# A two-layer encoder step on eight cores: where ScalarE and VectorE do their weight and tap work between the attention units

## The chip, the cores and the metric

The kernel runs on one Trainium2 chip, on all 8 of its cores. Each core computes its own share of the frames, and the cores exchange nothing: they recompute the overlaps. The metric is the device time in microseconds of the slowest core. The engines of a core are TensorE (PE, with its weight loads PEld), VectorE (DVE), ScalarE (ACT), GpSimd (POOL) and SyncE (SP), which issues the weight transfers. Each engine takes its instructions in the order of its own program and waits on semaphores that others raise.

## The reference

Two layers of a streaming encoder, for one prompt of 512 frames (16 learned frames in front) and 64 frames of a running stream. Cut to what matters:

```
for each layer:
  xn = rmsnorm(x);  q, k, v, B, C, h, a, g, gates = split(xn @ w_in)
  y_attn = softmax(rotary(q) @ [rotary(k); sink]) @ v @ w_attn_out     # window of 128 frames, 16 heads, 2 kv heads
  y_sc   = (B * conv3(C * h)) @ w_sc_out
  y_cf   = silu(layernorm(conv31(a * sigmoid(g)))) @ w_cf_out
  x += (sigmoid(gate_a) * y_attn + sigmoid(gate_s) * y_sc + sigmoid(gate_c) * y_cf) @ w_o
  x += (silu(conv3(up_g)) * conv3(up_u)) @ w_down,   up = rmsnorm(x) @ w_up
y = rmsnorm(x)
```

## The kernel before, in words

Activations lie channel-major on chip, weights are streamed. A weight *panel* is 128 output channels by the whole contraction (8 tiles of 128x128), 512 KB, loaded by SyncE. There are 174 panels per layer, in an order written out by hand: head panels (GLU pair, k, v, q), the 24 short-convolution panels (`sc`, `sh`, `sb` for each of 8 tiles), then the gates and output maps (`ga`, `wa`, `gs`, `ws`, ...), `wo`, and the feed-forward panels.

The function `schedule()` makes one list, `STEPS`, and every engine's program walks over the same list, taking its own part of each step. The order of the work on an engine is the order of this list.

In layer 0 a panel is multiplied in three passes: weights and activations are split into a high and a low half, and TensorE adds high x high, high x low and low x high (L681 to L683, 24 matmuls of 258 or 260 columns per panel). ScalarE makes the high half `w_hi` (`weights_hi`, L785), VectorE the low half `w_lo` (`weights_lo`, L1027; in later stages GpSimd takes some). In a panel's step p, VectorE begins with `weights_lo(p+3)`, and ScalarE ends with `weights_hi(p+4)` (at `sh` panels it comes first); both are called `following(p)`, each engine with its own. `weights_hi(p+4)` also needs panel p to be done on TensorE, since there are four buffers. A raw weight buffer is loaded again as soon as its `w_lo` is made. Layer 1 multiplies in one pass of plain fp32 and splits nothing.

Attention is cut into *units*: 64 queries of 2 heads (or 2 queries of 8 heads) against 193, 321 or 385 keys, 34 units in layer 0 and 10 in layer 1. Four units with the same keys form a group, whose output product is made at its end. The unit steps stand among the short-convolution panels: in layer 0 the pattern is panel `sc`, two units, panel `sh`, two units, panel `sb`, one unit. In the step of unit n

- TensorE makes the scores of n (L750; they need the exp of n-2), turns the probabilities of n-2 (L761; they need `probs` of n-2), and where n-3 ended a group, makes that group's output product (L774; it needs the turned copies of n-3);
- VectorE takes the reciprocal of unit n-1's sum (L1325), then the negated maximum of n, `neg_max` (L1331); behind an output product it makes the low half of the output (L1339);
- ScalarE scales the probabilities of n-1 (L946), makes the exp of n with its sum (L956), copies the turned probabilities of n-2 (L967; at the start of a group only after the output product of the group before), and behind an output product copies it out (L977).

The short convolution's own steps are: `sc`, ScalarE copies the panel out (L841); `sh`, VectorE multiplies (L1151) and adds the state to two columns (L1154), ScalarE makes the first tap (L848); `sb`, VectorE makes two taps (L1161) and the product with the panel (L1164).

The 31 taps of the long convolution run beside all this: GpSimd takes five of the eight tiles (L605, L608), VectorE three (L1035), one or two taps behind most panels, by a table `share[p]`. All taps must be done before the layer norm's sum (L710), which follows some panels of `ws`.

Of the kernel before, what the change touches and what calls it, by code (L numbers as in the profile page):

```python
# [185 lines left out]
STEPS = schedule()  # L186
PANEL_LIST = [(s[1], s[2], s[3]) for s in STEPS if s[0] == "panel"]


# [44 lines left out]
def encoder(nc, at, weights, xt, vecs, consts, trig, masks, types, sinks, xmask, sel, kcache, vcache, ck, cv,  # L234
# [544 lines left out]
    def _(act):  # L779
# [17 lines left out]
        for step, l, a, b, *rest in STEPS:  # L797
            if step == "panel":
# [43 lines left out]
                elif a == "sh":  # L842

                    following(p)
                    act.wait_ge(*upto("short_given", (l, b)))
# [10 lines left out]
                elif a in ("ug", "uu"):  # L856
# [12 lines left out]
                    if a == "uu":  # L869
# [3 lines left out]
                        if l == 0:  # L873
                            late.append((l, b))
                if a not in ("sh", "ug", "uu"):
                    following(p)
# [57 lines left out]
            elif step == "unit":  # L934
# [5 lines left out]

                n = a - 1
                if 0 <= n < units:
                    rows, nk = rows_keys(n)
                    pr = P[0:rows, n % (LAG + 1), 0:nk]
                    act.wait_ge(*upto("inv_sum", (l, n)))
                    A.activation(pr, pr, ACT.Copy, scale=rinv[0:rows, n % 4:n % 4 + 1]).then_inc(*up("probs", (l, n)))  # L946
                n = a
                if n < units:
# [10 lines left out]
                if 0 <= n < units:  # L959
                    act.wait_ge(*upto("turned", (l, n)))  # L960
                    g = UNITS[l][n][0]
                    if UNITS[l][n][3] == 0 and g:
                        act.wait_ge(*upto("pv", (l, g - 1)))
                    elif l and n == 0:
                        act.wait_ge(*upto("pv", (l - 1, len(GROUPS[l - 1]) - 1)))
                    for dst, src in turned_copies(l, n):
                        A.activation(dst, src, ACT.Copy).then_inc(*up(*turned_out(l, n)))  # L967
                n = a - LAG - 1
                if n >= 0 and UNITS[l][n][5]:
                    g, b, kv, _, _, _ = UNITS[l][n]  # L970
                    q0, nq = BLOCKS[l][b][0:2]
                    r = head_rows(kv)
                    act.wait_ge(*upto("pv", (l, g)))
                    if l and g == 0:
                        act.wait_ge(*upto("panel", l * PANELS - 1))
                    to = (bw if l else bh)[r, :, B0[l] + q0:B0[l] + q0 + nq]
                    A.activation(to, group_columns(l, g, PS[r, B_OUT, :]), ACT.Copy).then_inc(*up("out_hi", (l, g)))  # L977
            elif step == "split" and l == 0:

# [43 lines left out]
    def _(dve):  # L1023
# [47 lines left out]
        for step, l, a, b, *rest in STEPS:  # L1071
            if step == "panel":
# [132 lines left out]
                elif a[0] == "d":  # L1205
# [4 lines left out]
                    else:  # L1210
                        dve.wait_ge(*upto(*residual(l, 2, b)))
                    V.tensor_tensor(r, r, ps, ALU.add).then_inc(*up(*free))
                for m, k in share.get(p, ()):
                    tap(l, m, k)
# [103 lines left out]
            elif step == "unit":  # L1318
                units = len(UNITS[l])
                n = a - 1  # L1320
                if 0 <= n < units:
                    _, _, _, _, nh, _ = UNITS[l][n]
                    rows = nh * BLOCKS[l][UNITS[l][n][1]][1]
                    dve.wait_ge(*upto("exp", (l, n)))
                    V.reciprocal(rinv[0:rows, n % 4:n % 4 + 1], sums[0:rows, n % 4:n % 4 + 1]).then_inc(*up("inv_sum", (l, n)))  # L1325
                n = a
                if n < units:
                    _, b, _, _, nh, _ = UNITS[l][n]
                    rows, nk = nh * BLOCKS[l][b][1], BLOCKS[l][b][3]
                    dve.wait_ge(*upto("scores", (l, n)))  # L1330
                    V.tensor_reduce(nm[0:rows, n % 4:n % 4 + 1], PS[0:rows, B_SCORE[n % 2], 0:nk], AX.X, ALU.min).then_inc(*up("neg_max", (l, n)))  # L1331
                n = a - LAG - 1
                if l == 0 and n >= 0 and UNITS[l][n][5]:
# [256 lines left out]
```

## Time and profile before

| what | value |
|---|---|
| three timed runs | 1009.8, 1012.22, 1069.89 us (median 1012.22) |
| profiled execution, time of the slowest core | 1007.84 us |
| its span in the profile (core 6) | 1006.1 us |
| spans of the eight cores | 1002.8 to 1006.1 us |
| TensorE busy, share of the span | 94% |
| VectorE, ScalarE, GpSimd | 64%, 41%, 44% |
| chain that ended last | TensorE 67%, VectorE 23%, ScalarE 5% |
| layer 0's attention stretch | about 127 to 257 us |
| layer 1's attention stretch | about 710 to 765 us |

The profile is of one execution, on its slowest core; times in it count from the first instruction. A busy share of TensorE is not TensorE at its peak, since the ends of matmuls are modelled. Where two instructions of an engine overlap by some 0.1 us, the duration of one is longer than the time for which it holds the engine.

### The profile page before, as it was taken

What the parts mean: (1) busy time and instruction counts of PE and PEld (TensorE: products, weight loads), DVE (VectorE), ACT (ScalarE), POOL (GpSimd) and SP (SyncE); (2) the same over time, 40 slices, a digit from 0 to 9 for tenths busy, and PEclk for the clock granted to TensorE, in tenths of its full rate; (3) what the DMA queues carried; (4) which work ended last, traced back from release to release, by engine and by line L of the source; (5) the groups of instructions that cost most, each with busy time, mean ns of one, the idle gap of its engine ahead of it and who ended that gap; (6) DMA issues with size and microseconds to landing.
All of it is one profiled execution on the core that took longest, in us unless ns stands there. A gap on an engine that the chain in (4) does not pass through costs nothing.

```text
span 1006.1 us, 19694 instructions; the slowest of 8 cores (1002.8 to 1006.1 us)
## 1 busy us (share of the span) xinstructions
PE 944.0 (94%) x7420; PEld 899.5 (89%) x7420; DVE 639.7 (64%) x1439; ACT 416.8 (41%) x935; POOL 443.6 (44%) x639
## 2 busy tenths in 40 slices
PE   6998888999998989999999999899999999999994
PEld 5998776766998989989999999899979999999994
DVE  6899965655998676558768588847744321243341
ACT  5442356674542674456556465100441061221130
POOL 1799999999996022113222220288884000000001
PEclk8999989999999999999999999999999999999998
DMA  9744543322455555526665655798768999899970
GB/s 246 212 142 136 145 123 105 97 93 85 126 169 144 160 170 187 164 88 182 178 188 168 207 169 181 235 270 252 233 187 183 299 315 280 254 269 307 292 222 13
DMA packets 53421, 188.06 MB, mean 187 GB/s; under 512 B 6980, under 2 KB 7311, under 8 KB 53253
## 3 DMA queue, kind: packets, MB, share of 16 engines
q1 hardware_dynamic: 51408, 183.38, 61.7%
q0 software_dynamic: 1760, 2.75, 1.2%
q8 instruction: 59, 0.97, 0.4%
q10 hardware_dynamic: 160, 0.69, 0.3%
q14 instruction: 34, 0.28, 0.1%
HBM read 185.86 MB, written 1.06 MB: 186 GB/s over the span
## 4 chain that ended last, share of the span: by engine, by line
PE 67%; DVE 23%; ACT 5%; issue 3%; DMA 1%; POOL 0%; SPq 0%; DVEq 0%; ACTq 0%; POOLq 0%
PE ps L674 29%; PE ps L681 11%; PE ps L682 11%; PE ps L683 11%; DVE w_lo L1027 7%; DVE acc_short L1035 4%; PE ps L774 3%; PE ps L750 1%; DMA w_slots<-in_weights 1%; ACT w_hi L785 1%; PE ps L761 1%; PE ps L700 1%; DVE normed L1291 1%; DVE xn_hi_lo L1300 1%; DVE tmp L1190 1%
## 5 line engine op out<-in xcount | busy, mean ns | idle before, releaser
L681 PE MATMUL ps<-xn_hi_lo,w_hi 128*128 128x258 f32 (+3 forms) x944 | 278.6, 295 | 7.6 <-DVE q_kv L1137 2.6
L682 PE MATMUL ps<-xn_hi_lo,w_hi 128*128 128x258 f32 (+3 forms) x944 | 274.1, 290 | 0.0
L683 PE MATMUL ps<-xn_hi_lo,w_lo 128*128 128x258 f32 (+3 forms) x944 | 274.0, 290 | 0.0
L785 ACT ACTIVATE w_hi<-w_slots 128x1024 fp32r<-128x1024 f32 (+1 forms) x174 | 181.9, 1048 | 132.4 <-PE ps L683 105.4
L674 PE MATMUL ps<-xn_whole,w_slots 128*128 128x128 f32 (+2 forms) x1888 | 224.7, 279 | 5.5 <-DVE xn_whole L1256 2.7
L674 PEld LDWEIGHTS ps<-xn_whole,w_slots 128*128 128x128 f32 x1888 | 219.7, 193 | 9.5 <-issue 7.8
L1027 DVE TENSOR_TENSOR w_lo<-w_slots,w_hi 128x1024 fp32r<-128x1024 f32 (+1 forms) x146 | 183.3, 1257 | 23.8 <-ACT w_hi L785 23.2
L681 PEld LDWEIGHTS ps<-xn_hi_lo,w_hi 128*128 128x128 f32 x944 | 181.8, 193 | 15.8 <-issue 9.1
L608 POOL TENSOR_TENSOR acc_short<-acc_short,tap_products 128x258 f32<-128x258 f32 (+1 forms) x270 | 170.7, 632 | 40.7 <-POOL tap_products L605 1.2
L682 PEld LDWEIGHTS ps<-xn_hi_lo,w_hi 128*128 128x128 f32 x944 | 182.1, 193 | 0.3
L683 PEld LDWEIGHTS ps<-xn_hi_lo,w_lo 128*128 128x128 f32 x944 | 181.6, 192 | 0.3
L605 POOL TENSOR_SCALAR tap_products<-glu,vec 128x258 f32<-128x258 f32 (+1 forms) x270 | 178.4, 661 | 0.0
L613 POOL TENSOR_TENSOR w_lo<-w_slots,w_hi 128x1024 fp32r<-128x1024 f32 (+1 forms) x28 | 66.4, 2372 | 216.9 <-ACT w_hi L785 216.9
L1035 DVE SCALAR_TENSOR_TENSOR acc_short<-glu,vec,acc_short 128x106 f32<-128x106 f32 (+1 forms) x210 | 107.3, 511 | 4.7
L631 POOL DMA_DIRECT2D out_ff_out<-ffn_tail x2 | 1.1, 552 | 219.6 <-ACT ffn_tail L867 219.6
L681 PE MATMUL ps<-branch_hi_lo,w_hi 128*128 128x256 f32 (+1 forms) x304 | 87.3, 287 | 4.2 <-DVE branch_hi_lo L1345 2.8
L682 PE MATMUL ps<-branch_hi_lo,w_hi 128*128 128x256 f32 (+1 forms) x304 | 85.6, 282 | 0.0
L683 PE MATMUL ps<-branch_hi_lo,w_lo 128*128 128x256 f32 (+1 forms) x304 | 85.2, 280 | 0.0
L864 ACT ACTIVATE tmp<-ps,vec 128x256 f32<-128x256 f32 (+1 forms) x88 | 34.9, 396 | 109.2 <-PE ps L674 84.2
L674 PE MATMUL ps<-branch_whole,w_slots 128*128 128x128 f32 x608 | 73.3, 276 | 0.5
L674 PEld LDWEIGHTS ps<-branch_whole,w_slots 128*128 128x128 f32 x608 | 70.2, 192 | 1.4 <-ACT branch_whole L1018 1.1
L1188 DVE SCALAR_TENSOR_TENSOR tmp<-ps,vec,tmp 128x256 f32<-128x256 f32 (+1 forms) x88 | 34.2, 388 | 47.0 <-ACT ffn_tail L867 47.0
(169 smaller groups left out, 1251.1 us busy)
## 6 DMA issues: line engine op xcount, KB each, us to landing
w_slots<-in_weights SPq DMA_DIRECT2D x316, 512.0 KB, 5.0
w_slots<-in_weights SPq DMA_DIRECT2D x32, 448.0 KB, 4.7
x_layer<-in_xt SPq DMA_DIRECT2D x4, 448.0 KB, 6.7
vec<-in_vecs SPq DMA_DIRECT2D x1, 800.0 KB, 15.1
q_kv<-in_types ACTq DMA_DIRECT2D x1, 516.0 KB, 6.8
cos_sin<-in_trig POOLq DMA_DIRECT2D x1, 448.0 KB, 6.8
cos_sin<-in_trig POOLq DMA_DIRECT2D x1, 392.0 KB, 8.9
out_y<-x_layer POOLq DMA_DIRECT2D x8, 39.0 KB, 2.6
```

Source lines behind the costliest of these rows:

```text
L605: GP.tensor_scalar(part, src, w, 1.0, ALU.mult, ALU.mult).then_inc(*up("tap_part", (l, m, k)))
L608: GP.tensor_tensor(dst, dst, part, ALU.add).then_inc(*up("tap_late", (l, m, k)))
L613: GP.tensor_tensor(wl[:, q % WS, 0:w], raw[:, q % RAWS, 0:w], f(wh[:, q % WS, 0:w]), ALU.subtract).then_inc(*up(*lowered(q)))
L674: end = T.matmul(out, wslot[:, slot_of(p), ch], whole(a, k), start=k == 0, stop=last)
L681: T.matmul(out, wh[:, p % WS, ch], hi[:, x], start=k == 0, stop=False)
L682: T.matmul(out, wh[:, p % WS, ch], lo[:, x], start=False, stop=False)
L683: end = T.matmul(out, wl[:, p % WS, ch], hi[:, x], start=False, stop=last)
L785: A.activation(wh[:, p % WS, 0:w], raw[:, p % RAWS, 0:w], ACT.Copy).then_inc(*up("w_hi", p))
L864: A.activation(dst, ps[:, 0:n - S_H], ACT.Identity, bias=0.0, scale=col(l, "ffw", m * 3)).then_inc(*up("ff_first", (l, m)))
L1027: V.tensor_tensor(wl[:, p % WS, 0:w], raw[:, p % RAWS, 0:w], f(wh[:, p % WS, 0:w]), ALU.subtract).then_inc(*up("w_lo", p))
L1035: inst = V.scalar_tensor_tensor(dst, src, col(l, "cfw", m * CF_K + k), dst, ALU.mult, ALU.add)
L1188: V.scalar_tensor_tensor(o, ps[:, 1:1 + w], col(l, "ffw", m * 3 + 1), o, ALU.mult, ALU.add).then_inc(*up("ff_tap", (l, m)))
```

## The change

Two sets are worked out from the list of steps: `UNIT_FOLLOWS`, the panels that a unit follows directly, and `PANEL_FOLLOWS`, the units that something else than a unit follows.

- ScalarE: behind a panel of `UNIT_FOLLOWS`, `following(p)` (the split `weights_hi(p+4)`) is not issued; the panel is held, and the split is issued at the end of the last unit step before the next panel.
- VectorE: behind such a panel its taps are not taken; they are taken in the last unit step before the next panel, behind that unit's `neg_max`. `weights_lo(p+3)` stays first in the panel's step.
- Both: in a unit step of `PANEL_FOLLOWS` the reciprocal (VectorE, behind the taps) and the scaling of the probabilities (ScalarE, behind the turned copies) of unit n itself are made at once, not in the step of unit n+1. In the other units they stay where they were.

In layer 0 this concerns all 23 panels from the first `sh` on (27 to 49). In layer 1 the split does not exist, and only the scaling and the taps move. No instruction is added or removed.

```diff
--- before.py
+++ after.py
@@ -185,6 +185,8 @@
 
 STEPS = schedule()
 PANEL_LIST = [(s[1], s[2], s[3]) for s in STEPS if s[0] == "panel"]
+UNIT_FOLLOWS = {s[4] for s, t in zip(STEPS, STEPS[1:]) if s[0] == "panel" and t[0] == "unit"}
+PANEL_FOLLOWS = {(s[1], s[2]) for s, t in zip(STEPS, STEPS[1:]) if s[0] == "unit" and t[0] != "unit"}
 
 
 def tiles_in(kind):
@@ -841,7 +843,8 @@
                     A.activation(tmp[:, b % 2, 0:n], ps, ACT.Copy).then_inc(*up(*free))
                 elif a == "sh":
 
-                    following(p)
+                    if p not in UNIT_FOLLOWS:
+                        following(p)
                     act.wait_ge(*upto("short_given", (l, b)))
                     if b >= 2:
                         act.wait_ge(*upto("short_out", (l, "sb", b - 2)))
@@ -872,7 +875,9 @@
                         A.activation(g, g, ACT.Silu).then_inc(*up("ff_silu", (l, b)))
                         if l == 0:
                             late.append((l, b))
-                if a not in ("sh", "ug", "uu"):
+                if p in UNIT_FOLLOWS:
+                    held = p
+                elif a not in ("sh", "ug", "uu"):
                     following(p)
             elif step == "sq":
                 n = norm_n(l, a)
@@ -938,12 +943,14 @@
                     _, b, _, _, nh, _ = UNITS[l][n]
                     return nh * BLOCKS[l][b][1], BLOCKS[l][b][3]
 
-                n = a - 1
-                if 0 <= n < units:
+                def scale_probs(n):
                     rows, nk = rows_keys(n)
                     pr = P[0:rows, n % (LAG + 1), 0:nk]
                     act.wait_ge(*upto("inv_sum", (l, n)))
                     A.activation(pr, pr, ACT.Copy, scale=rinv[0:rows, n % 4:n % 4 + 1]).then_inc(*up("probs", (l, n)))
+
+                if 0 < a <= units and (l, a - 1) not in PANEL_FOLLOWS:
+                    scale_probs(a - 1)
                 n = a
                 if n < units:
                     rows, nk = rows_keys(n)
@@ -965,6 +972,8 @@
                         act.wait_ge(*upto("pv", (l - 1, len(GROUPS[l - 1]) - 1)))
                     for dst, src in turned_copies(l, n):
                         A.activation(dst, src, ACT.Copy).then_inc(*up(*turned_out(l, n)))
+                if (l, a) in PANEL_FOLLOWS and a < units:
+                    scale_probs(a)
                 n = a - LAG - 1
                 if n >= 0 and UNITS[l][n][5]:
                     g, b, kv, _, _, _ = UNITS[l][n]
@@ -975,6 +984,8 @@
                         act.wait_ge(*upto("panel", l * PANELS - 1))
                     to = (bw if l else bh)[r, :, B0[l] + q0:B0[l] + q0 + nq]
                     A.activation(to, group_columns(l, g, PS[r, B_OUT, :]), ACT.Copy).then_inc(*up("out_hi", (l, g)))
+                if (l, a) in PANEL_FOLLOWS:
+                    following(held)
             elif step == "split" and l == 0:
 
                 if b == 0:
@@ -1210,6 +1221,9 @@
                     else:
                         dve.wait_ge(*upto(*residual(l, 2, b)))
                     V.tensor_tensor(r, r, ps, ALU.add).then_inc(*up(*free))
+                if p in UNIT_FOLLOWS:
+                    held = p
+                    continue
                 for m, k in share.get(p, ()):
                     tap(l, m, k)
             elif step == "sq" and (l, a) == (0, 1):
@@ -1317,18 +1331,26 @@
                 dve.wait_ge(*upto("ff_given", (l, 3)))
             elif step == "unit":
                 units = len(UNITS[l])
-                n = a - 1
-                if 0 <= n < units:
+
+                def invert_sums(n):
                     _, _, _, _, nh, _ = UNITS[l][n]
                     rows = nh * BLOCKS[l][UNITS[l][n][1]][1]
                     dve.wait_ge(*upto("exp", (l, n)))
                     V.reciprocal(rinv[0:rows, n % 4:n % 4 + 1], sums[0:rows, n % 4:n % 4 + 1]).then_inc(*up("inv_sum", (l, n)))
+
+                if 0 < a <= units and (l, a - 1) not in PANEL_FOLLOWS:
+                    invert_sums(a - 1)
                 n = a
                 if n < units:
                     _, b, _, _, nh, _ = UNITS[l][n]
                     rows, nk = nh * BLOCKS[l][b][1], BLOCKS[l][b][3]
                     dve.wait_ge(*upto("scores", (l, n)))
                     V.tensor_reduce(nm[0:rows, n % 4:n % 4 + 1], PS[0:rows, B_SCORE[n % 2], 0:nk], AX.X, ALU.min).then_inc(*up("neg_max", (l, n)))
+                if (l, a) in PANEL_FOLLOWS:
+                    for m, k in share.get(held, ()):
+                        tap(l, m, k)
+                    if a < units:
+                        invert_sums(a)
                 n = a - LAG - 1
                 if l == 0 and n >= 0 and UNITS[l][n][5]:
                     g, b, kv, _, _, _ = UNITS[l][n]
```

## Rows read from the trace of the kernel before

**Rows 1.** stages; columns: us, busy us (instructions) per engine, granted clock, DMA share, GB/s

```profile
127.00:257.00 130.00, 115.31 (x740) 91.97 (x739) 81.75 (x166) 78.61 (x229) 118.73 (x156) 0.96 0.33 98
257.00:290.00 33.00, 33.00 (x277) 33.00 (x276) 32.46 (x45) 16.58 (x24) 30.48 (x32) 1.00 0.48 148
710.00:765.00 55.00, 55.00 (x417) 47.35 (x417) 29.99 (x100) 24.84 (x69) 45.87 (x123) 1.00 0.67 202
```

**Rows 2.** waits of TensorE, 127 to 258 us: total, times, longest

```profile
PE ps L761 <- ACT probs L946: 12.1, 12, 2.0
```

**Rows 3.** timeline at unit 12: start us, us, instruction [idle before, releaser]

```profile
168.76 1.05 ACT L785 ACTIVATE w_hi<-w_slots 128x1024 fp32r<-128x1024 f32 x1
169.70 0.45 ACT L946 ACTIVATE probs<-probs,inv_sum 128x193 f32<-128x193 f32 x1
170.05 0.42 ACT L956 ACTIVATE probs<-ps,neg_max 128x193 f32<-128x193 f32 x1
170.21 0.44 PE L761 MATMUL ps<-con,probs 128*128 128x128 f32 x2 [1.29 <-ACT probs L946]
170.45 0.43 ACT L967 ACTIVATE probs_turned<-ps 128x128 f32<-128x128 f32 x2
170.59 0.16 DVE L1325 RECIPROCAL inv_sum<-exp_sum 128x1 f32<-128x1 f32 x1 [0.88 <-ACT probs L956]
170.67 0.34 DVE L1331 TENSOR_REDUCE neg_max<-ps 128x1 f32<-128x193 f32 x1
```

**Rows 4.** timeline where VectorE waits for ScalarE's split

```profile
254.56 1.05 ACT L785 ACTIVATE w_hi<-w_slots 128x1024 fp32r<-128x1024 f32 x1
255.64 1.23 DVE L1027 TENSOR_TENSOR w_lo<-w_slots,w_hi 128x1024 fp32r<-128x1024 f32 x1 [0.38 <-ACT w_hi L785]
```

**Rows 5.** groups of instructions, 127 to 257 us: busy us, mean ns, idle before

```profile
L1027 DVE TENSOR_TENSOR w_lo<-w_slots,w_hi 128x1024 fp32r<-128x1024 f32 x24 | 30.8, 1285 | 0.5 <-ACT w_hi L785 0.4
L1035 DVE SCALAR_TENSOR_TENSOR acc_short<-glu,vec,acc_short 128x258 f32<-128x258 f32 x24 | 15.2, 634 | 0.0
```

**Rows 6.** timeline of unit 14, where a group ends

```profile
174.01 1.07 PE L774 MATMUL ps<-probs_turned,v_pairs 128*64 128x512 f32 x2
174.59 0.50 ACT L848 ACTIVATE tmp<-tmp,vec 128x258 f32<-128x258 f32 x1
176.17 0.43 ACT L967 ACTIVATE probs_turned<-ps 128x128 f32<-128x128 f32 x2 [0.34 <-PE ps L774]
176.50 0.59 ACT L977 ACTIVATE branch_hi_lo<-ps 64x512 fp32r<-64x512 f32 x1
177.13 0.68 DVE L1339 TENSOR_TENSOR branch_hi_lo<-ps,branch_hi_lo 64x512 fp32r<-64x512 f32 x1 [2.21 <-ACT branch_hi_lo L977]
```

**Rows 7.** timeline of VectorE at an sb panel: taps and product

```profile
179.19 1.61 DVE L1161 SCALAR_TENSOR_TENSOR tmp<-tmp,vec 128x258 f32<-128x258 f32 x2
180.91 0.43 DVE L1164 TENSOR_TENSOR acc_short<-ps,tmp 128x258 f32<-128x258 f32 x1
```

**Rows 8.** timeline: unit 0's exp, neg_max of units 2 and 32, output product

```profile
128.98 0.42 ACT L956 ACTIVATE probs<-ps,neg_max 128x193 f32<-128x193 f32 x1
134.15 0.33 DVE L1331 TENSOR_REDUCE neg_max<-ps 128x1 f32<-128x193 f32 x1
236.05 0.33 DVE L1331 TENSOR_REDUCE neg_max<-ps 16x1 f32<-16x193 f32 x1
240.67 1.07 PE L774 MATMUL ps<-probs_turned,v_pairs 128*64 128x512 f32 x2
```

**Rows 9.** timeline: scaling of a unit with 321 keys

```profile
208.46 0.57 ACT L946 ACTIVATE probs<-probs,inv_sum 128x321 f32<-128x321 f32 x1
```

**Rows 10.** timeline: GpSimd's last tap, TensorE's sum for the layer norm

```profile
314.91 0.74 POOL L608 TENSOR_TENSOR acc_short<-acc_short,tap_products 128x258 f32<-128x258 f32 x1
320.42 3.80 PE L710 MATMUL ps<-acc_short,con 128*128 128x258 f32 x16
```

**Rows 11.** a stretch behind TensorE's waits; columns as in the first group

```profile
135.00:140.00 5.00, 5.00 (x24) 4.96 (x24) 1.68 (x3) 1.52 (x9) 4.55 (x8) 0.50 0.61 193
```

## The prediction, made before the result was known

> **What bounds the kernel now.** I first read the table of stages, because the change touches only the two attention stretches. In layer 0's (127 to 257 us) TensorE is busy 115.3 of 130 us; in layer 1's (710 to 765) it is busy all 55 [rows 1]. So only layer 0 has something to win. The waits of TensorE there come next: 12.1 us in 12 waits of a transpose (L761) for ScalarE's scaled probabilities (L946) [rows 2]. The timeline shows why. After panel 35 ScalarE splits a weight panel at 168.76, and only behind that scales unit 11's probabilities at 169.70, so the transpose starts at 170.21 after 1.29 us of idling [rows 3]. That is the wait that the change goes for.
>
> **The change part by part.** In code order, panel p makes ScalarE issue `weights_hi(p+4)` and VectorE issue `weights_lo(p+3)`, which waits for `w_hi(p+3)`. Before, ScalarE issues `w_hi(p+4)` right behind panel p, ahead of the units, and VectorE wants it only behind those units, at panel p+1. After, ScalarE issues it behind the last unit before panel p+1, and VectorE's first instruction of panel p+1 waits for exactly that one. Queued behind this wait on VectorE are the panel's own steps and the next unit's `neg_max`; for `neg_max` waits ScalarE's exp, for exp the reciprocal, for that the scaling, and behind the scaling now stands the next `w_hi`. The two engines, which worked side by side, become one closed loop, passed once per panel. This wait does not exist in the trace's attention stretch; its price follows from rows of the same instructions.
>
> Hops: `w_hi` start to `w_lo` start 1.08 us, from the one place shown where VectorE does wait for it (254.56 to 255.64, 0.03 after its end) [rows 4]. `w_lo` holds VectorE 1.20 (mean 1.285, less the 0.08 by which its instructions overlap: a reciprocal of 0.16 at 170.59 is followed at 170.67) [rows 3, 5]. `neg_max` to exp 0.34+0.03 = 0.37; exp to reciprocal 0.54 (170.05 to 170.59); reciprocal to scaling 0.16+0.03 = 0.19; exp to turned copies 0.40 (170.05 to 170.45); scaling to exp 0.35 (169.70 to 170.05) [rows 3]; copies to the next 0.33 (176.17 to 176.50) [rows 6].
>
> Between two panels lie two units or one. From the first `neg_max`, two units run: exp 0.37, copies 0.77, scaling 1.10 (the reciprocal at 0.91 allows 1.10 too), exp 1.45, copies 1.85, reciprocal 1.99, scaling 2.18, next `w_hi` 2.53. One unit: exp 0.37, copies 0.77, scaling 1.10, `w_hi` 1.45. The moved tap is hidden: it runs while exp runs; uncovered it would cost about its mean of 0.63 [rows 5]. So from `w_hi` to `w_hi`:
> - panel sc and two units: 1.08 + 1.20 + 2.53 = 4.81
> - panel sh and two units: VectorE multiplies (0.43+0.03, as the product in rows 7) and adds two columns (0.16+0.03, as a reciprocal in rows 3), ScalarE's first tap (L848) holds it 0.50-0.10 [rows 6], then exp: 1.08 + 1.20 + 0.46 + 0.19 + 0.40 + 2.16 = 5.49
> - panel sb and one unit: two taps 1.72 (179.19 to 180.91), a product 0.43-0.08 [rows 7]: 1.08 + 1.20 + 1.72 + 0.35 + 1.45 = 5.80
>
> Together 16.1 us per three panels and five units. From `neg_max` of unit 2 to that of unit 32 there are six such rounds: 96.6.
>
> Seven units there also finish a group. Its output product on TensorE takes 2.16 to the next copies (174.01 to 176.17), ScalarE's copy out 0.60, VectorE's low half starts 0.63 after it and holds VectorE 0.60 (0.68-0.08) [rows 6]. Where the unit stands alone (6, 26) this adds 0.6. Where it is the second of two (10, 18, 30) the product must wait for the copies of the unit before (end 0.77+0.42 = 1.19), ends the wait at 1.22+2.16 = 3.38, and `w_hi` follows at 3.38+0.33+0.35+0.60 = 4.66 instead of 2.53: 2.1 each, and a third key tile makes it 3.1 for unit 30. Where it is the first of two (14, 22), reciprocal and scaling come behind the low half: 1.10+0.63+0.60+0.19 = 2.52 instead of 1.10, 1.4 each. Sum 1.2 + 7.3 + 2.8 = 11.3. Units 24 to 31 have 321 keys: scaling 0.57 against 0.45 [rows 3, 9]; taking 0.1 for each of their other small steps too (an estimate from that row), 3.0 in all.
>
> The loop thus needs 96.6 + 11.3 + 3.0 = 110.9 us where the trace has 236.05 - 134.15 = 101.9 [rows 8]: **+9.0**. The start: exp of unit 0 sits at 128.98 behind a table load in both. Then scaling is at 128.98+0.54+0.19 = 129.71, `w_hi(31)` at 130.06, and one sb segment without copies later (1.08+1.20+1.72+0.35, exp 0.37, reciprocal 0.54, scaling 0.19, 0.35) `w_hi(32)` at 135.86 and `neg_max(2)` at 138.14 instead of 134.15: **+4.0**. The end: the last large output product follows `neg_max(32)` after 240.67 - 236.05 = 4.6 us, since it now queues behind a panel [rows 8]; after, TensorE waits for it, and it comes at 1.85+0.52+0.03 = 2.4: **-2.2**. Net **+10.8 us**. The 12.1 us of waits disappear as such; what is late next is exp and the output products, for which TensorE waits instead.
>
> Edits costed at nothing: weight transfers (the slot is freed by `w_lo`, later by the same shift, but each panel is wanted three panels, some 16 us, after it is issued; bound 0); layer 1, where only scaling and taps move and TensorE has no wait to lose [rows 1]: the cover is its own matmuls, bound -1 to +1. The shift is not absorbed later: from 257 to 290 VectorE is busy 32.5 of 33 us [rows 1], so it starts its bound work later by the whole shift. An error of 0.2 us per segment over some 20 segments is 4 us either way: +7 to +15 for the loop as I read it.
>
> VectorE's wait stops all that is queued behind it: in the row at 255.64 it idles 0.38 us for `w_hi` [rows 4]. The Trainium skill says the same against this change (PSUM — Partial Sum Buffer, Engine vs sequencer instructions): the queues of ScalarE, VectorE and GpSimd are strict FIFO. By that rule the sum stands; if `neg_max` could pass the waiting `w_lo`, the first rival's time would hold.
>
> **The rivals.** *The loop does not bind* (faster): TensorE keeps ahead and the 12.1 us of waits go. For it: those waits are real, and probabilities would be ready before the panel instead of behind it. Its price has a cap: GpSimd's last tap ends at 314.91+0.74 = 315.65 and the layer norm's sum, which needs it, starts at 320.42 [rows 10], so at most 4.8 us come through: 1007.84 - 4.8 = 1003. It decides when a round of the loop, now 110.9/6 = 18.5, falls below TensorE's own work in a round, 17.0 x 115.3/130 = 15.1 [rows 1, 8]; that is 1.1 us per panel, as much as the whole `w_hi`. Halfway there lies no change. Against it: each hop has a row.
>
> *The clock falls too* (slower by over 2%): right behind two waits ahead of unit 3, the longer of 2.0 us [rows 2], the granted clock is 0.50 from 135 to 140, the 1.2 GHz level [rows 11], and in those 5 us only 24 matmuls, one panel, run; at the 2.4 GHz level, where 277 run in 33 us [rows 1], a panel takes 2.9. The loop leaves TensorE some 3.4 us idle a round. Should ten of 22 panels run at the lower level and half of their 2.1 us more come through, it is +10 on top: 1007.84 + 10.8 + 10 = 1029. It decides once a slowed panel outlasts the slack that the loop leaves. Against: many waits of about 1 us passed in the trace without a fall. In the Trainium skill (TensorE: Matmul & The Clock Gate, A second HAM failure mode: psum-queue depth-cycling) short idle times between groups of matmuls make the clock swing; by that rule this rival's time would come.
>
> **How the numbers follow.** Likeliest is the closed loop: 1007.84 (a span of 1006.1 and 1.7 around it, which the change leaves) + 10.8 = 1018.6 for an execution like the profiled one. That one stands 4.4 us below the median of the runs shown (1012.22) and 2.0 below their fastest (1009.8); I add 2: **1021 us**, its own range 1016 to 1027, chance 0.67. The loop not binding, or only enough to break even: 1005 to 1013, chance 0.20. The clock as well: 1031 on the same footing, and beyond, chance 0.13. The range that holds 8 in 10 takes in most of the break-even cases and the near end of the clock's: 1007 to 1031. Two per cent, about what a measurement of this kernel can tell from no change, is 20 us: slower by that only in the far part of the clock's case (0.09), faster by that is out of reach because of the cap (0.01), within it 0.90.
>
> **What would show it.** Right: VectorE's `w_lo` (L1027) waits for ScalarE's `w_hi` in the attention stretch, some 20 times for about 1.4 us each (scaling 0.35, then 1.08); TensorE's waits for scaling shrink, and waits for exp and for the turned copies ahead of the output products take their place; `neg_max` of unit 32 some 13 us later; the later stages shifted as a whole, layer 1 equal in length. Wrong: no such wait of `w_lo`, the stretch shorter, and TensorE waiting for GpSimd's taps at the layer norm's sum; or several windows with a granted clock of 0.5 in the stretch.

## The result and the profile after

Four runs of the changed kernel gave 1025.4 to 1029.45 us, median 1027.42, beside a median of 1011.01 for the kernel before: a ratio of **1.0178, 95% interval 1.0163 to 1.0194**. That is some 18 us slower, within two per cent, where 1021 us was forecast (range 1007 to 1031). The profiled execution took 1026.04 us, with a span of 1024.2 (core 2). The ratio leaves out slow executions such as one of 1069.89 us of the kernel before, and as several cores granted a lower clock in every run of the experiments, those are compared by the mean span of cores 6 and 7, over the executions in which both kept 0.955 or more.

All of the loss arises in layer 0's attention stretch. Milestones of the changed kernel (start, duration, instruction): `neg_max` of units 2 and 32, the last large output product, the layer norm's sum in layers 0 and 1.

```profile
138.63 0.34 DVE L1348 TENSOR_REDUCE neg_max<-ps 128x1 f32<-128x193 f32 x1
258.11 0.34 DVE L1348 TENSOR_REDUCE neg_max<-ps 16x1 f32<-16x193 f32 x1
260.62 1.07 PE L776 MATMUL ps<-probs_turned,v_pairs 128*64 128x512 f32 x2 [0.55 <-ACT probs_turned L974]
337.56 3.65 PE L712 MATMUL ps<-acc_short,con 128*128 128x258 f32 x16
819.96 1.93 PE L712 MATMUL ps<-acc_short,con 128*128 128x106 f32 x16
```

Against [rows 8] `neg_max` of unit 2 is 4.48 us later, that of unit 32 22.06, the product 19.95; against [rows 10] the first sum is 17.14 later. The sum in layer 1 (802.34 before) is 17.62 later: nothing is added between the two.

What TensorE, VectorE and ScalarE wait for from 120 to 280 us (total, times, longest):

```profile
ACT probs L963 <- DVE neg_max L1348: 35.4, 14, 4.1
DVE w_lo L1038 <- ACT w_hi L787: 27.6, 24, 1.7
...
PE ps L776 <- ACT probs_turned L974: 12.2, 7, 3.7
...
PE ps L752 <- ACT probs L963: 7.2, 6, 3.0
...
PE ps L763 <- ACT probs L950: 0.4, 1, 0.4
```

The transposes' waits for scaled probabilities, 12.1 us [rows 2], are down to 0.4: the change does what it says. In their place VectorE waits 24 times for the split, ScalarE for `neg_max`, and TensorE for turned copies and exp. One passage of the loop, panel sh and two units, both engines in order of time:

```profile
141.21 1.04 ACT L787 ACTIVATE w_hi<-w_slots 128x1024 fp32r<-128x1024 f32 x1
142.28 1.25 DVE L1038 TENSOR_TENSOR w_lo<-w_slots,w_hi 128x1024 fp32r<-128x1024 f32 x1 [1.47 <-ACT w_hi L787]
143.46 0.42 DVE L1162 TENSOR_TENSOR tmp<-ps,tmp 128x260 f32<-128x260 f32 x1
144.10 0.51 ACT L851 ACTIVATE tmp<-tmp,vec 128x258 f32<-128x258 f32 x1 [1.85 <-DVE tmp L1165]
144.52 0.40 ACT L963 ACTIVATE probs<-ps,neg_max 128x193 f32<-128x193 f32 x1
145.61 0.41 ACT L963 ACTIVATE probs<-ps,neg_max 128x193 f32<-128x193 f32 x1
146.69 1.04 ACT L787 ACTIVATE w_hi<-w_slots 128x1024 fp32r<-128x1024 f32 x1
```

From split to split this is 5.48 us, where the hops (the steps from one instruction to the next that waits for it) summed to 5.49. Before, the split stood ahead of the units and VectorE waited for it at one place [rows 4]. What was not in the sum stands at units 10, 18 and 30. Here is the product of unit 10's group, and then the stages (us, busy us and instructions of PE, PEld, DVE, ACT, POOL, granted clock, DMA share, GB/s):

```profile
162.19 1.97 PE L776 MATMUL ps<-probs_turned,v_pairs 128*64 128x512 f32 x2 [3.58 <-ACT probs_turned L974]
164.08 1.97 PE L776 MATMUL ps<-probs_turned,v_single 64*64 64x512 f32 x2
```

```profile
127.00:257.00 130.00, 110.60 (x647) 83.12 (x646) 73.51 (x145) 69.37 (x205) 117.84 (x168) 0.88 0.27 82
160.00:165.00 5.00, 2.81 (x4) 0.58 (x4) 2.43 (x8) 2.00 (x8) 4.41 (x8) 0.50 0.31 105
165.00:170.00 5.00, 5.00 (x21) 4.02 (x20) 2.03 (x3) 2.53 (x6) 4.56 (x7) 0.51 0.00 0
```

TensorE waited 3.58 us for the turned copies; in that wait the granted clock fell to 0.50, the 1.2 GHz level, and two matmuls take 1.97 us that took 1.07 in [rows 6]. Over the stretch the clock is 0.88, not 0.96 [rows 1].

### The profile page after: what moved, and what is told of

The parts are those of the page before. It is cut to its first block, busy times and chain, and to the rows that moved or that the text cites. A ratio compares the mean times of both kernels' runs of the same rounds, so it can differ in the third digit from the quotient of the medians.

```text
span 1024.2 us, 19694 instructions; the slowest of 8 cores (1019.3 to 1024.2 us)
## 1 busy us (share of the span) xinstructions
PE 955.9 (93%) x7420; PEld 904.7 (88%) x7420; DVE 634.4 (62%) x1439; ACT 416.7 (41%) x935; POOL 425.1 (42%) x639
## 4 chain that ended last, share of the span: by engine, by line
PE 65%; DVE 21%; ACT 8%; issue 4%; DMA 1%; POOL 0%; SPq 0%; DVEq 0%; ACTq 0%; POOLq 0%
PE ps L676 27%; PE ps L683 11%; PE ps L684 11%; PE ps L685 11%; DVE w_lo L1038 6%; DVE acc_short L1046 3%; ACT w_hi L787 2%; PE ps L776 2%; ACT probs L963 1%; DMA w_slots<-in_weights 1%; ACT probs_turned L974 1%; DVE tmp L1172 1%; PE ps L702 1%; PE ps L752 1%; DVE tmp L1201 1%
## 5 line engine op out<-in xcount | busy, mean ns | idle before, releaser
L683 PEld LDWEIGHTS ps<-xn_hi_lo,w_hi 128*128 128x128 f32 x944 | 183.4, 194 | 19.7 <-issue 12.8
L610 POOL TENSOR_TENSOR acc_short<-acc_short,tap_products 128x258 f32<-128x258 f32 (+1 forms) x270 | 173.7, 643 | 40.7 <-POOL tap_products L607 1.2
L684 PEld LDWEIGHTS ps<-xn_hi_lo,w_hi 128*128 128x128 f32 x944 | 184.2, 195 | 0.3
L607 POOL TENSOR_SCALAR tap_products<-glu,vec 128x258 f32<-128x258 f32 (+1 forms) x270 | 156.9, 581 | 0.0
L1046 DVE SCALAR_TENSOR_TENSOR acc_short<-glu,vec,acc_short 128x106 f32<-128x106 f32 (+1 forms) x210 | 100.2, 477 | 4.9 <-DVE glu L1105 0.3
```

The lines of the kernel that those rows point to most:

```text
L607: GP.tensor_scalar(part, src, w, 1.0, ALU.mult, ALU.mult).then_inc(*up("tap_part", (l, m, k)))
L610: GP.tensor_tensor(dst, dst, part, ALU.add).then_inc(*up("tap_late", (l, m, k)))
L683: T.matmul(out, wh[:, p % WS, ch], hi[:, x], start=k == 0, stop=False)
L684: T.matmul(out, wh[:, p % WS, ch], lo[:, x], start=False, stop=False)
L1046: inst = V.scalar_tensor_tensor(dst, src, col(l, "cfw", m * CF_K + k), dst, ALU.mult, ALU.add)
```

## The experiments

The table compares the mean span of cores 6 and 7. The interval is that of the ratio to the kernel before, run on the same chip in between; for the changed kernel there are only its four executions above, set against the one profiled execution of the kernel before. The last column is `neg_max` of unit 32 on core 6 (before 236.05, changed kernel 256.61).

| run | span against before | ratio, 95% interval | neg_max of unit 32 |
|---|---|---|---|
| changed kernel (four executions) | +17.2 | none, one execution before | 256.61 |
| split back | +0.8 | 1.0008, 0.9978 to 1.0039 | 226.12 |
| split alone | +20.7 | 1.0207, 1.0188 to 1.0225 | 261.93 |
| low half behind too | +1.4 | 1.0014, 0.9995 to 1.0033 | 226.24 |
| waits filled | +13.7 | 1.0136, 1.0089 to 1.0183 | 251.91 |
| split behind exp | +11.4 | 1.0113, 1.0090 to 1.0137 | 248.57 |
| split behind exp, filled | +11.5 | 1.0114, 1.0095 to 1.0134 | 247.20 |
| taps back | +25.4 | 1.0252, 1.0229 to 1.0275 | 268.00 |
| three splits back | +17.6 | 1.0175, 1.0165 to 1.0185 | 257.99 |
| scaling alone | +2.6 | 1.0026, 1.0008 to 1.0044 | 241.24 |
| taps alone | +0.6 | 1.0006, 0.9986 to 1.0025 | 235.88 |
| split back, a tile off GpSimd | +4.1 | 1.0041, 0.9987 to 1.0095 | 248.93 |
| split back, norm later | +7.6 | 1.0076, 1.0058 to 1.0093 | 226.54 |

The theory: the split behind the units closes a loop between ScalarE and VectorE, and the loop is longer than TensorE's work. Rivals: the moved scaling or taps cost the time; or the clock does.

**Split back: the changed kernel without the split's move.**

```diff
-                    if p not in UNIT_FOLLOWS:
-                        following(p)
+                    following(p)
...
-                if (l, a) in PANEL_FOLLOWS:
-                    following(held)
```

> The changed kernel with ScalarE's split put back behind its own panel; scaling in the unit's own step and the moved taps stay. Theory (closed loop: VectorE's low half is first in the panel's step and wants the split that ScalarE issues only just before): the waits of w_lo for w_hi in the attention stretch, 27.6 us after the change, fall to under 3, the waits for scaling stay away too, and the time is 3 to 5 us below before (ratio 0.995 to 0.997), no lower because the layer norm's sum waits for GpSimd's taps. Rival (the early scaling or the taps ahead of the reciprocal hold the engines up): still 10 us or more above before, ratio 1.01 or higher.

It is as fast as before, where 3 to 5 us less were expected, with a stretch 9.9 us shorter; up to unit 32 VectorE's low half waits nowhere. Its waits on core 6, within the stretch and at the layer norm's sum, and GpSimd's last tap:

```profile
PE ps L776 <- ACT probs_turned L971: 3.7, 3, 1.4
PE ps L712 <- POOL acc_short L610: 4.9, 1, 4.9
316.60 0.73 POOL L610 TENSOR_TENSOR acc_short<-acc_short,tap_products 128x258 f32<-128x258 f32 x1
```

The sum starts at 307.76 and then stands for the taps of VectorE (2.9 us) and of GpSimd; behind that, from 315 to 320 us, the clock is 0.50. This is the cap that the first rival named, and a lower one than its 4.8 us: what the stretch wins is lost there, as the last tap ends at 317.33 instead of 315.65 and the sum behind it runs at half clock.

**Split alone: the kernel before with only the split's move.**

```diff
-                    following(p)
+                    if p not in UNIT_FOLLOWS:
+                        following(p)
...
+                if (l, a) in PANEL_FOLLOWS:
+                    following(held)
```

> The kernel before with only the split moved behind the units; scaling and taps where they were. Theory (closed loop): as slow as the changed kernel or slower, since the tap (about 0.55 us) and the reciprocal now stand inside the loop once per panel: 0.3 to 0.4 us more per segment, ratio 1.018 to 1.028, w_lo waiting some 20 times. Rival (scaling and taps are the cause): ratio 0.998 to 1.003.

The split's move alone costs 20.7 us, at least as much as all parts together. The reciprocal, still behind the next panel, waits with VectorE, and the transposes wait for the scaling:

```profile
PE ps L763 <- ACT probs L951: 24.7, 14, 3.3
```

So the other two parts, once the split has moved, take away a part of what it brings in.

**Low half behind too: the split stays behind the units, and VectorE's low half goes behind them as well.**

```diff
-                following(p)
+                if p not in UNIT_FOLLOWS:
+                    following(p)
...
+                    following(held)
```

> The changed kernel with VectorE's low half moved as well, from the head of the panel's step to the end of the last unit step behind the panel, so that the split it wants was issued a whole panel earlier. ScalarE's order stays as changed. Theory (closed loop): no wait of w_lo for w_hi is left, ratio 0.995 to 1.000. Rival (the split's late place on ScalarE itself, by late copies out of the panels): stays at 1.01 or higher.

Both halves moved by the same distance: VectorE's low half waits nowhere in the stretch, and the time is that of the split put back (ratio 1.0014, where 0.995 to 1.000 was expected). It is not the late split that costs, but the early wait for it.

**Waits filled: 12 unused matmuls ahead of the output products of units 10, 18 and 30.**

```diff
+                    if l == 0 and a in (10, 18, 30):
+                        pe.wait_ge(*upto(*used(p + 1 - BANKS)))
+                        for _ in range(12):
+                            T.matmul(PS[:, (p + 1) % BANKS, 0:STREAM], ones, ident, start=True, stop=True)
```

> The changed kernel with 12 extra matmuls on constants, into the next panel's free bank, ahead of the three output products that wait for turned copies (units 10, 18 and 30 of layer 0); their results are overwritten. Theory (the loop costs about 11 us, and the fallen clock, under which these products took about 4 us instead of 2, the other 6 to 7): the clock stays at 1.0 at these three places and 5 to 7 us come back, ratio 1.011 to 1.013. Rival (the clock is the main cause): ratio 1.005 or lower. Rival (the clock costs nothing, the loop alone is worth 18 us): ratio 1.017 to 1.02.

Core 6, unit 10's product, the fill ahead of unit 18's (12 matmuls, 24 instructions in the trace), and the stretch up to `neg_max` of unit 32:

```profile
160.53 1.07 PE L780 MATMUL ps<-probs_turned,v_pairs 128*64 128x512 f32 x2 [0.92 <-ACT probs_turned L978]
161.53 1.07 PE L780 MATMUL ps<-probs_turned,v_single 64*64 64x512 f32 x2
188.20 4.47 PE L772 MATMUL ps<-con 128*128 128x128 f32 x24
```

```profile
127.00:251.90 124.90, 112.86 (x716) 90.78 (x715) 74.06 (x142) 68.42 (x204) 113.47 (x159) 0.95 0.26 84
```

The product takes 1.07 again. From split to split the segments of units 10, 18 and 30 last 7.78, 8.43 and 9.01 us, against 9.56, 8.91 and 11.13 on the same core of the changed kernel; at 18 the fill itself took 4.47 us and held the product back. `neg_max` of unit 32 comes 4.7 us sooner, and the span is some 3.5 us shorter, where 5 to 7 were expected: that is the share that the filler could take from the clock. By its interval alone the ratio does not exclude the rival without any share of the clock (1.017 to 1.02); the segments do. Most of the loss stays though the stretch's clock is 0.95, near the 0.96 of before (0.87 on the same core of the changed kernel): that part is the loop.

**Split behind exp: three instructions further forward, and the same with the fill.**

```diff
+                if (l, a) in PANEL_FOLLOWS:
+                    following(held)
...
-                if (l, a) in PANEL_FOLLOWS:
-                    following(held)
```

> The changed kernel with ScalarE's split moved forward by three instructions only: it stays in the last unit before the next panel, but stands right behind that unit's exp, ahead of the turned copies, of the scaling and of a group's copy out. Closed loop: a segment loses copies-to-scaling-to-split (about 0.7 us of 4.8 to 5.8) and, at the group ends, the whole wait for the output product; 16.1 us a round become about 14, below TensorE's own 15.1, so the loop stops binding: neg_max of unit 32 back at 226 to 238 us, the time -14 to -18 against the changed kernel, that is -2 to +4 against the kernel before (held there by GpSimd's taps). Rival (it is the place behind the unit's small instructions as such, or the clock, and not the length of the loop): within 4 us of the changed kernel.

> The run with the split right behind exp, with 12 matmuls more (into a free bank, their result unused) ahead of the output products of units 10, 18 and 30. There TensorE waited only some 16 us from 127 us to neg_max of unit 32 (at 248.6 us), but was busy 106 us instead of the 92 of the run with the split undone, at a mean clock of 0.89 instead of 0.98. Clock: with the falls taken away TensorE's busy time goes back towards 95 us, neg_max of unit 32 to 230 to 240 us, the time to +2 to +6 against the kernel before (+11 without the fill). Loop (the two engines' closed loop still binds, and the clock only uses up waits that would be there anyway): neg_max of unit 32 at 244 to 249 us, time +9 to +12.

A miss: +11.4 instead of -2 to +4. Plain segments did shrink (sc 4.10 to 4.32, sh 4.86 to 5.00, sb 5.06 to 5.55 us), as worked out. The groups' ends did not. In order of time, unit 22 on core 6 of the run without the fill:

```profile
204.79 1.04 ACT L787 ACTIVATE w_hi<-w_slots 128x1024 fp32r<-128x1024 f32 x1
206.21 1.07 PE L776 MATMUL ps<-probs_turned,v_pairs 128*64 128x512 f32 x2 [1.82 <-ACT probs_turned L976]
208.99 0.59 ACT L988 ACTIVATE branch_hi_lo<-ps 64x512 fp32r<-64x512 f32 x1
209.61 0.68 DVE L1361 TENSOR_TENSOR branch_hi_lo<-ps,branch_hi_lo 64x512 fp32r<-64x512 f32 x1 [2.06 <-ACT branch_hi_lo L988]
211.16 1.05 ACT L787 ACTIVATE w_hi<-w_slots 128x1024 fp32r<-128x1024 f32 x1
```

The turned copies now stand behind the split, the product waits for them, and the copy out, VectorE's low half and the next exp wait for the product: 6.37 us. The fill raises the stretch's clock and leaves the time:

```profile
127.00:245.00 118.00, 106.50 (x689) 85.78 (x688) 73.05 (x144) 67.12 (x201) 107.31 (x148) 0.94 0.29 92
```

Here 0.94, without the fill 0.88 in the same window, and +11.5 for +11.4: the loop still binds, through the groups' ends, and the clock was not the cause here.

**Taps back: VectorE's taps again between the low half and the next `neg_max`.**

```diff
-                if p in UNIT_FOLLOWS:
-                    held = p
-                    continue
...
-                    for m, k in share.get(held, ()):
-                        tap(l, m, k)
```

> The changed kernel with VectorE's taps back in the panel's own step, between the low half of the split and the next unit's neg_max; split and scaling stay as changed. Closed loop: a tap now stands inside the loop, 0.55 us (0.63 less the overlap of 0.08) in each of some 22 segments: +8 to +14 us against the changed kernel, +25 to +32 against the kernel before; neg_max of unit 32 at 266 to 272 us. Rival (the moved taps are part of the cost, as they stand ahead of the unit's reciprocal): 0 to 5 us faster than the changed kernel.

`neg_max` of unit 32 is 11.4 us later than in the changed kernel and the time some 8 us up: a tap that stands in the loop adds its own length at each passage, as the loop's arithmetic says.

**Three splits back: at the panels ahead of units 9, 17 and 29 alone.**

```diff
+EARLY = {s[4] for s, t in zip(STEPS, STEPS[1:]) if s[0] == "panel" and t[0:3] in (("unit", 0, 9), ("unit", 0, 17), ("unit", 0, 29))}
...
-                    if p not in UNIT_FOLLOWS:
+                    if p not in UNIT_FOLLOWS or p in EARLY:
```

> The changed kernel with ScalarE's split behind the units at 19 of the 22 places, and back in the panel's own step at three: the panels ahead of units 9, 17 and 29, whose second unit has to wait for a group's output product (units 10, 18, 30). From split to split these three segments last 9.6, 8.9 and 11.7 us in the changed kernel, 7.8, 8.4 and 9.0 with matmuls filled in ahead of the products. If the closed loop is what makes these segments long: there VectorE's low half of the split no longer waits, the split no longer waits for the copy out, and the segments come to the 7.5, 7.2 and 8.9 us of the run with the split undone, as the product is then still waited for but no more: neg_max of unit 32 at 248 to 252 us instead of 257, time -5 to -9 against the changed kernel, that is +9 to +13 against the kernel before. Rival (the wait for the product and the clock's fall behind it come from the moved scaling and copies, whatever the split does): the three segments within 1 us of those of the changed kernel, time within 3 us of it.

A miss again: no gain, where 5 to 9 us were expected. With the next one, unit 10's segment lasts 15.15 us where the changed kernel has 9.56 + 5.76 = 15.32 (core 2 in both), unit 18's 15.51 for 15.00, unit 30's 16.90 for 18.26. The product at unit 10, two windows behind it, and VectorE:

```profile
161.88 1.97 PE L777 MATMUL ps<-probs_turned,v_pairs 128*64 128x512 f32 x2 [3.58 <-ACT probs_turned L975]
```

```profile
162.50:165.00 2.50, 2.50 (x4) 0.29 (x2) 0.37 (x2) 0.10 (x2) 2.20 (x5) 0.50 0.13 54
167.50:170.00 2.50, 2.50 (x14) 2.50 (x13) 2.47 (x3) 0.00 (x0) 2.35 (x4) 0.50 0.00 0
```

```profile
158.78 1.25 DVE L1039 TENSOR_TENSOR w_lo<-w_slots,w_hi 128x1024 fp32r<-128x1024 f32 x1 [1.47 <-ACT w_hi L788]
167.28 0.69 DVE L1362 TENSOR_TENSOR branch_hi_lo<-ps,branch_hi_lo 64x512 fp32r<-64x512 f32 x1 [4.41 <-ACT branch_hi_lo L987]
168.01 1.41 DVE L1039 TENSOR_TENSOR w_lo<-w_slots,w_hi 128x1024 fp32r<-128x1024 f32 x1
169.34 1.58 DVE L1173 SCALAR_TENSOR_TENSOR tmp<-tmp,vec 128x258 f32<-128x258 f32 x2
171.02 0.43 DVE L1176 TENSOR_TENSOR acc_short<-ps,tmp 128x258 f32<-128x258 f32 x1
```

The wait for the product and the fall are the same, and this edit could not change them. The split that it brings forward is read by the low half behind the product (168.01, no wait; 0.39 us in the changed kernel). The low half ahead of the product still waits 1.47 us for the split held behind unit 8 (158.78), which the edit leaves where it was. So the run shows only that the split behind the product costs next to nothing: at unit 10 VectorE, from the copy out on, has its low halves, two taps and the product with the panel to do without a break up to the next `neg_max`, while TensorE runs the panel at 1.2 GHz beside it; at unit 18 VectorE waits 0.96 us for that panel. The time is also what the rival forecast (the moved scaling and copies make the wait, whatever the split does). But with all splits back they stand as here, and the longest wait of a product for its turned copies is 1.4 us: they alone do not make it.

**Scaling alone (with its reciprocal), and taps alone, each put into the kernel before.**

```diff
-                n = a - 1
-                if 0 <= n < units:
+                if 0 < a <= units and (l, a - 1) not in PANEL_FOLLOWS:
+                    scale_probs(a - 1)
...
+                if (l, a) in PANEL_FOLLOWS and a < units:
+                    scale_probs(a)
```

> The kernel before with only the scaling of probabilities and its reciprocal moved into their own unit's step; split and taps where they were. If it is the moved scaling that takes away TensorE's waits: as the run with the split undone, neg_max of unit 32 at 226 to 232 us instead of 236, time -1 to +2 against the kernel before. Rival (the moved taps do it, by letting neg_max come 0.6 us sooner): neg_max of unit 32 at 234 to 238 us, waits of the transposes as before.

```diff
+                if p in UNIT_FOLLOWS:
+                    held = p
+                    continue
...
+                if (l, a) in PANEL_FOLLOWS:
+                    for m, k in share.get(held, ()):
+                        tap(l, m, k)
```

> The kernel before with only VectorE's taps moved behind neg_max of the last unit before the next panel; split, scaling and its reciprocal where they were. Scaling alone moved neg_max of unit 32 out to 241 us on a core of full clock, scaling and taps together brought it in to 226. If the taps' move is a gain by itself (each neg_max comes 0.55 us sooner): neg_max of unit 32 at 222 to 230 us instead of 236, time -2 to +2 against the kernel before, held by GpSimd's taps. Rival (the two only pay together: the taps fill VectorE's wait for exp ahead of the moved reciprocal, and where the reciprocal has not moved there is no such wait to fill): neg_max of unit 32 at 233 to 238 us, TensorE's waits for the scaling as before, time within 1.5.

Neither theory holds alone. The moved scaling by itself lengthens the stretch by 5 us, though it ends the transposes' waits. VectorE and TensorE of that run, core 6, and the stretch:

```profile
DVE inv_sum L1331 <- ACT probs L960: 20.8, 30, 1.7
```

```profile
PE ps L776 <- ACT probs_turned L971: 6.8, 3, 2.7
```

```profile
127.00:241.00 114.00, 103.43 (x618) 81.57 (x616) 71.34 (x146) 69.59 (x204) 103.92 (x140) 0.88 0.31 94
```

The reciprocal, right behind `neg_max`, holds VectorE's queue until exp is done: 20.8 us in 30 waits, against 12.3 in 23 with the taps in between (split back). TensorE waits up to 2.7 us for a product, against 1.4 there, and the clock falls to 0.88. The taps alone change nothing. Only together do they shorten the stretch.

**A tile of the 31-tap convolution from GpSimd to VectorE, and the norm one panel later, both with the split back.**

```diff
-DVE_GROUPS = (((7,), (0,), (1,)), ((7,), (0,), (1,), (2,)))
-POOL_GROUPS = (((4,), (5,), (6,), (3,), (2,)), ((4,), (5,), (6,), (3,)))
+DVE_GROUPS = (((7,), (0,), (1,), (2,)), ((7,), (0,), (1,), (2,)))
+POOL_GROUPS = (((4,), (5,), (6,), (3,)), ((4,), (5,), (6,), (3,)))
...
```

> The changed kernel with the split back in the panel's own step (as in the run that undid it), and layer 0's tile 2 of the 31-tap convolution on VectorE instead of GpSimd, with two taps instead of one behind each short panel. Cap by GpSimd: its last tap, at 315 us before, comes some 38 us sooner (a fifth of the 190 us in which it has five tiles), so the 10 us that the attention stretch is shorter come through: first instruction of the layer norm's sum at 305 to 310 us instead of 320, time -7 to -12 against the kernel before. Rival (VectorE binds next: it is busy 32.5 of 33 us from 257 to 290, and has 31 taps more, some 20 us): the sum then waits for VectorE, time -3 to +5.

```diff
-LN_FIRST = 5
+LN_FIRST = 6
```

> The kernel with the split back in the panel's own step (scaling and taps as changed), and the layer norm of the convolution's output begun one gated panel later (LN_FIRST 6 instead of 5, in both layers; VectorE's taps shared out as before). There the first instruction of the norm's sum was at 308 us and TensorE then stood some 8 us for the last taps of VectorE (311) and GpSimd (317), in two or three waits, with the clock at its lower level behind them. Cap by the taps: one panel of 3 us fills a part of that wait, and the clock's fall behind it gets shorter: -2 to -5 us against that kernel, -1 to -4 against the kernel before. Rival (what comes behind the norm, its split ahead of the last gated panels, now is late): +1 to +5 against the kernel before.

Two attempts to bring the 10 us through; neither does. The first is not told apart from the kernel before (0.9987 to 1.0095), the second is 7.6 us slower, outside both of its forecasts. With 40 taps in the stretch instead of 18, VectorE is busy 90.3 of 122 us up to `neg_max` of unit 32, which comes at 248.93, 23 us behind the run with the split back, at a mean clock of 0.86; the time lies where the rival put it. With the norm later, GpSimd still makes the sum wait 6.6 us, and two panels behind it wait 7.3 us for their split input (2.8 with the norm where it was). No version here beats the kernel before.

## Why the prediction held, point by point, and where it missed

The measured 1027.42 us lies in the stated range, but the range held it because it was drawn wide for the rivals: the forecast was 1021, and the loop's own range, 1016 to 1027, just missed it. Up to the last large output product +10.8 us was forecast, +7 to +15 with its error, and 19.95 came. The mechanism was right; one term of its sum was far too small, three others a little, and the clock had a share in that.

- **The closed loop: shown.** Putting the split back, or moving the low half along, takes the loss away; the split alone brings it. Segments with 193 keys and without a group's end: sc 4.80 and 4.85 (4.81 predicted; 5.11 right behind the group's end at unit 6), sh 5.48 (5.49; 6.09 right behind that at unit 18), sb 5.65 to 5.76 (5.80). By the strict FIFO of the Trainium skill (PSUM — Partial Sum Buffer, Engine vs sequencer instructions) nothing passes the waiting low half; the traces agree, with 24 waits of 1.15 us on average (some 20 of 1.4 predicted).
- **The start and the end:** +4.48 (+4.0 predicted); the last product 2.51 us behind `neg_max` of unit 32 (2.4).
- **The step that failed: "2.1 each" and "3.1 for unit 30"**, the groups' ends at the second of two units. From unit 2 to unit 32 the loop took 119.5 us, not 110.9. At units 10 and 18 the segments last 9.56 and 8.91, that is 4.07 and 4.10 over the plain 5.49 and 4.81; at 30 it is 11.69, some 2.6 more than 5.49, 3.1 and about 0.5 for its 321 keys. The term counted the product at 2.16 us; at units 10 and 18 it took 3.9, as the clock had fallen in the waits ahead of it. These three make 6.6 of the 8.6 us; with the waits filled, units 10 and 30 come to 7.78 and 9.01 (core 6), near the 7.6 and 9.1 of the sum. Units of 321 keys hold about 0.9 of the rest (segments there are some 0.8 longer, 0.6 was counted), the segment of units 19 and 20 (6.09) 0.6 and that of unit 14 (7.22) 0.3.
- **The clock as a rival of its own** (ten panels of 22, +10 on top) was the wrong shape, but not empty: one of the signs named for being wrong, several windows at 0.5 in the stretch, was there (160 to 170, 192.5 to 200, 242.5 to 247.5 us). The clock fell at the three places where the loop makes TensorE wait for a product, 2.6 to 3.7 us, and near 136 us as in the kernel before [rows 11]; filling the three waits gave back 4.7 us at unit 32, not 10. The Trainium skill says (TensorE: Matmul & The Clock Gate, A second HAM failure mode: psum-queue depth-cycling) that short idle times of TensorE between groups of matmuls, if frequent, make its clock swing between two levels. This trace agrees in part: 0.50 from 160 to 170 us behind a wait of 3.58 us, but 1.00 from 210 to 215 us around one of 1.10.
- **The cap by GpSimd: shown** where the loop is gone, on the other side of the forecast: 9.9 us shorter in the stretch, none of it in the time, where the cap allowed 4.8.
- **"The shift is not absorbed later":** nearly. Of 19.95 us, 2.8 came back before the norm's sum, most of it in TensorE's wait for `short_lo`: 2.8 us before, 0.4 after.

What stays open: how much of the fall at unit 18 and of the slow panels is on the path, as the fill there was itself too long to tell; and what units 10, 18 and 30 would cost with the split ahead of their product put back, which no run here does by itself.

## What to carry to other kernels

An instruction moved behind the small ones on one engine is cheap only if its reader on the other engine moves as far: look for the wait that the reader would now make at the head of its queue, and follow the circle back; if it closes, sum its hops and compare with the busiest engine's work per round. Price every wait of TensorE in such a loop twice, once as time and once by what runs behind it at the lower clock. And ask what waits next, before counting a shorter stretch as gain.

## What the hardware showed beside that

GpSimd's taps ran faster as VectorE did less. From 127 to 257 us of the changed kernel (busy us, mean ns):

```profile
L610 POOL TENSOR_TENSOR acc_short<-acc_short,tap_products 128x258 f32<-128x258 f32 x83 | 61.4, 740 | 12.3
L607 POOL TENSOR_SCALAR tap_products<-glu,vec 128x258 f32<-128x258 f32 x82 | 57.0, 695 | 0.0
```

The two make one tap, 1435 ns. Before, they took 816 and 744 ns, 1560 for a tap, with VectorE busy 81.75 us instead of 73.51; with the split back 1590 with VectorE busy 92.25 us, with the low half behind too 1612 at 95.90 (same window, core 6). GpSimd's last tap moved from 314.91 to 294.77, on a core whose own stretch was 20 us longer. The Trainium skill (GPSIMD Engine Reference, Specifications) says that GpSimd's way to SBUF is shared with VectorE, with contention where a VectorE instruction has two SBUF inputs, as its taps have. The traces agree in the direction: 8% of a tap between the first two. They do not show it to be VectorE's alone, as the weight transfers rose along with its work (DMA share 0.27, 0.33, 0.34 and 0.35). It fits that the cap by GpSimd comes later, at 316.60, when VectorE's stretch is packed more tightly.
